# Two blocks with 32 experts on one core: the general path ahead of the last four experts, waits and parameter functions in other places, h seeded by TensorE

### What does this kernel compute?

```python
# block 1 (w_in, a gated recurrence, an LRU), then a mixture of experts
h = concat(meta, x)
h = h + mixer(rmsnorm(h, norm1_g), w_in, ...)
h = h + hier_moe(rmsnorm(h, norm2_g), w_group, ..., w_gate, w_up, w_down)   # 32 experts, 2 per token
x = rmsnorm(h, final_g)[:, N_META:]
# block 2
h = rmsnorm_2(x, norm1_g_2)
proj = h @ w_in_2            # q, k, v of three dilated attention groups, SGU, two gates
q = partial_rope(q, positions); k = partial_rope(k, positions)
o, lse = dilated_attention(q, k, v, window, dilation)
merged = gate_a * (attn @ w_proj_attn) + gate_b * (sgu @ w_proj_sgu)
x = x + merged @ w_out
x = x + (silu(h2 @ w_ffn_gate) * (h2 @ w_ffn_up)) @ w_ffn_down
return rmsnorm_2(x, final_g_2)
```

### What does the change do?

Four edits. The general path (all engines) moves from behind the last quad to ahead of it, with buffers of its own in a weight slot. In the first projection TensorE spreads both rstd rows after the first tile instead of after the second, and the wait for `classed` 1 moves behind the projection of unit 2 (and a second one stands ahead of unit 7). ScalarE's parameter functions go ahead of its first three evacuations, and VectorE makes their arguments earlier. TensorE copies three of the four parts of h into PSUM with an identity matmul while it waits for the routing; ScalarE copies the fourth only.

```diff
# sync: the same block moves from behind the loop to this place
             for m in range(MOE_UNITS):
+                if m == MOE_UNITS - QUNITS:
+                    sp.wait_ge(S("flag_set"), 1)
+                    over = sp.value_load(idx[0:1, 40:41], min_val=0, max_val=T)
+                    with sp.If(over > CAP):
+                        sp.wait_ge(S("unit_used"), MOE_UNITS - QUNITS)
...
# tensor
             for t in range(NT):
...
                 if t == 0:
                     turn_meta()
-                else:
                     spread_rstd(0)
+                    pe.wait_ge(S("x_scaled"), 2 * NT)
                     spread_rstd(1)
...
             logits(1, range(KC))
+            for t, half in ((0, 0), (0, 1), (1, 0)):
+                mm(bank[4 + 2 * t + half][:, :], ident[:, :], h[:, t, half * 512:(half + 1) * 512], start=True, stop=True)
             pe.wait_ge(S("chosen"), 1)
...
             for q in range(QUADS):
                 m = QUNITS * q
+                if q + 1 == QUADS:
+                    overflow()
                 pe.wait_ge(S("xgT_copied"), q + 1)
...
             combine((1,)).then_inc(S("combined"), 1)
-            over = pe.value_load(idx[0:1, 40:41], min_val=0, max_val=T)
-            with pe.If(over > CAP):
-                pe.wait_ge(S("raw_done"), 2)
...
             for n in range(11):
-                if n == 2:
-                    pe.wait_ge(S("classed"), 1)
-                if n == 9:
-                    pe.wait_ge(S("classed"), 2)
+                if n in (7, 9):
+                    pe.wait_ge(S("classed"), 1 if n == 7 else 2)
                 if n:
                     project_rows(take2(n), tiles, hn2c if n in (7, 8) else hn2)
...
+                if n == 2:
+                    pe.wait_ge(S("classed"), 1)
                 if 1 <= n <= 6:
                     turn_qk(n - 1)
# scalar
-            for t in range(NT):
-                act.wait_ge(S("norm_rstd"), 2 + t)
-                evac(v1[:, t, :], ACT.Copy, scale=stat[:, 16 + t:17 + t])
-            evac(v1[:, 2, :], ACT.Copy)
             act.wait_ge(S("log_args"), 1)
             A_(lbv, lbv, ACT.Exp).then_inc(S("param_acts"), 1)
             act.wait_ge(S("log_args"), 2)
             A_(m2sp, m2sp, ACT.Exp).then_inc(S("param_acts"), 1)
             act.wait_ge(S("param_acts"), 2)
             A_(m2sp, m2sp, ACT.Ln, bias=1.0).then_inc(S("param_acts"), 1)
+            for t in range(NT):
+                act.wait_ge(S("norm_rstd"), 2 + t)
+                evac(v1[:, t, :], ACT.Copy, scale=stat[:, 16 + t:17 + t])
+            evac(v1[:, 2, :], ACT.Copy)
...
-            for t in range(NT):
-                for half in range(2):
-                    last = A_(bank[4 + 2 * t + half][:, :], h[:, t, half * 512:(half + 1) * 512], ACT.Copy)
-            last.then_inc(S("h_held"), 1)
+            A_(bank[7][:, :], h[:, 1, 512:1024], ACT.Copy).then_inc(S("h_held"), 1)
...
# scalar and vector: overflow() ahead of the last quad, as on tensor
             for q in range(QUADS):
+                if q + 1 == QUADS:
+                    overflow()
```

More of the change, by code:

```diff
@@ L1 @@
+from collections import namedtuple
 from contextlib import ExitStack
@@ L75 @@
 ROWS = {"n1": 0, "n2": 1, "n4": 3}
+Bufs = namedtuple("Bufs", "xgT hT sel sw swT ysb sg")
 def whole(q, j):
@@ L226, in build, with bufs @@
         g2b = last_slot[:, KC * T:KC * T + D]
[L227 to L231, removed]
+        def bufs(o, ysb, sg):
+            return Bufs(o[:, 0:D].rearrange("p (c n) -> p c n", c=KC), o[:, D:D + DE].rearrange("p (k n) -> p k n", k=4),
+                        o[:, 1536:1792].rearrange("p (t e s) -> p t e s", t=NT, e=QE),
+                        o[:, 1792:2048].rearrange("p (t e s) -> p t e s", t=NT, e=QE),
+                        o[:, 2048:2304].rearrange("p (t n) -> p t n", t=NT), ysb, sg)
         hrow = h.rearrange("p t d -> p (t d)")
-        ysb = hrow[:, 0:D]
-        sg = hrow[:, D:D + DE]
+        main = bufs(arena, hrow[:, 0:D], hrow[:, D:D + DE])
+        over_bufs = bufs(last_slot, last_slot[:, 2304:2304 + D], last_slot[:, 2304 + D:2304 + D + DE])
         fgb = extra[:, UW - D:UW]
@@ L373, in _ @@
             for m in range(MOE_UNITS):
+                if m == MOE_UNITS - QUNITS:
[3 more added lines that the diff above has]
+                        sp.wait_ge(S("unit_used"), MOE_UNITS - QUNITS)
+                        with sp.Fori(0, PASSES - 1) as a:
+                            with sp.Fori(0, QUADS) as i:
+                                sp.wait_ge(S("over_y"), QUADS * a + i + 1)
+                                for j in range(8):
+                                    sp.dma_start(expert_dst(j, j), expert_unit(j, QE * i)).then_inc(S("over_landed"), 16)
+                                sp.wait_ge(S("over_gate_up"), QUADS * a + i + 1)
+                                for j in range(8, QUNITS):
+                                    sp.dma_start(expert_dst(j - 8, j), expert_unit(j, QE * i)).then_inc(S("over_landed"), 16)
+                        sp.wait_ge(S("over_y"), (PASSES - 1) * QUADS + 1)
                 s = MOE_SLOTS[m % NSLOT]
@@ L387, in _ @@
                 load_unit(s, m // QUNITS, m % QUNITS)
[L390 to L403, removed]
             for n, name in enumerate(B2_UNITS):
@@ L783, in expert, with gather @@
                 return w if n == 4 else w.rearrange("p e (k n) -> p e k n", k=2)
-            def gather(done):
+            def gather(done, o=main):
                 for k in range(KC):
@@ L789, in gather, with products @@
                         last = mm(bank[2 + k // 4][:, (k % 4) * P:(k % 4 + 1) * P], hfp[:, t, k, :],
-                                  sel[:, t].rearrange("p e s -> p (e s)"), start=(t == 0), stop=(t == NT - 1))
+                                  o.sel[:, t].rearrange("p e s -> p (e s)"), start=(t == 0), stop=(t == NT - 1))
                     if k % 4 == 3:
                         last.then_inc(S(done), 1)
-            def products(b, j, s):
+            def products(b, j, s, o=main):
                 w = expert(s, 2)
@@ L798, in products @@
                     for e in range(QE):
-                        last = mm(bank[b][e * CAP:(e + 1) * CAP, :], xgT[:, 2 * j + k, e * CAP:(e + 1) * CAP],
+                        last = mm(bank[b][e * CAP:(e + 1) * CAP, :], o.xgT[:, 2 * j + k, e * CAP:(e + 1) * CAP],
                                   w[:, e, k, :], start=(2 * j + k == 0), stop=(2 * j + k == KC - 1))
@@ L807, in products_of_four, with turn_hidden, turn_weights, combine @@
                     for e in range(QE):
-                        last = mm(bank[b][e * CAP:(e + 1) * CAP, :], xgT[:, k, e * CAP:(e + 1) * CAP],
+                        last = mm(bank[b][e * CAP:(e + 1) * CAP, :], main.xgT[:, k, e * CAP:(e + 1) * CAP],
                                   w[e][:, k, :], start=(k == 0), stop=(k == KC - 1))
                 return last
-            def turn_hidden():
+            def turn_hidden(o=main):
                 for k in range(4):
-                    last = tr(bank[0][:, k * P:(k + 1) * P], sg[:, k * P:(k + 1) * P], ident[:, :])
+                    last = tr(bank[0][:, k * P:(k + 1) * P], o.sg[:, k * P:(k + 1) * P], ident[:, :])
                 return last
-            def turn_weights():
+            def turn_weights(o=main):
                 for t in range(NT):
-                    last = tr(bank[1][:, t * P:(t + 1) * P], sw[:, t].rearrange("p e s -> p (e s)"), ident[:, :])
+                    last = tr(bank[1][:, t * P:(t + 1) * P], o.sw[:, t].rearrange("p e s -> p (e s)"), ident[:, :])
                 return last
-            def combine(halves=(0, 1)):
+            def combine(halves=(0, 1), o=main):
                 for t in range(NT):
                     for half in halves:
-                        last = mm(bank[4 + 2 * t + half][:, :], swT[:, t, :], ysb[:, half * 512:(half + 1) * 512],
+                        last = mm(bank[4 + 2 * t + half][:, :], o.swT[:, t, :], o.ysb[:, half * 512:(half + 1) * 512],
                                   start=False, stop=True, skip_group_check=True)
                 return last
-            def down(k, s):
+            def down(k, s, o=main):
                 w = expert(s, 4)
@@ L835, in down @@
                     for e in range(QE):
-                        last = mm(bank[2 + half][e * CAP:(e + 1) * CAP, :], hT[:, k, e * CAP:(e + 1) * CAP],
+                        last = mm(bank[2 + half][e * CAP:(e + 1) * CAP, :], o.hT[:, k, e * CAP:(e + 1) * CAP],
                                   w[:, e, half * 512:(half + 1) * 512], start=(k == 0), stop=(k == 3))
@@ L845, in down_of_four @@
                         for e in range(QE):
-                            last = mm(bank[2 + half][e * CAP:(e + 1) * CAP, :], hT[:, k, e * CAP:(e + 1) * CAP],
+                            last = mm(bank[2 + half][e * CAP:(e + 1) * CAP, :], main.hT[:, k, e * CAP:(e + 1) * CAP],
```

(144 more changed lines are left out.)

### What did one profiled run look like?

One profiled execution on the slowest core, in us unless ns is written; L12 is line 12 of the kernel. 1 busy time (PEld: TensorE's weight loads), 2 busy tenths in 40 slices (PEclk: granted clock), 3 DMA queues, 4 the chain that ended last, 5 costly groups with the idle time before them and its releaser, 6 DMA issues.

```text
span 1297.1 us, 12123 instructions
## 1 busy us (share of the span) xinstructions
PE 1101.8 (85%) x5320; PEld 692.1 (53%) x5320; DVE 261.6 (20%) x596; ACT 179.2 (14%) x350; POOL 16.2 (1%) x50
## 2 busy tenths in 40 slices
PE   7999999998766475656565689999999989999997
PEld 3789988855222231212121244444788658888643
DVE  2534443423100000000000141101452320000000
ACT  1322335002000000000000121111333010000000
POOL 1000000000000000000000000000000000000000
PEclk9999999998887787887787999999999989999999
DMA  9632336658999999999999972444314444453200
GB/s 347 215 131 95 131 130 259 259 219 354 428 428 428 427 428 428 427 428 427 428 427 415 386 281 95 169 146 162 130 66 130 130 129 147 150 175 130 98 17 16
DMA packets 89807, 318.31 MB, mean 245 GB/s; under 512 B 8852, under 2 KB 34568, under 8 KB 79000
## 3 DMA queue, kind: packets, MB, share of 16 engines
q1 hardware_dynamic: 81840, 314.58, 62.3%
q10 hardware_dynamic: 7912, 2.92, 0.9%
HBM read 316.44 MB, written 1.05 MB: 245 GB/s over the span
## 4 chain that ended last, share of the span: by engine, by line
PE 69%; DMA 24%; DVE 2%; SPq 2%; ACTq 1%; ACT 1%; issue 1%; POOL 0%; POOLq 0%
DMA arena<-in_w_gate 23%; PE bank L1107 12%; PE bank L557 11%; PE bank L566 11%; PE bank L740 5%; PE bank L733 5%; PE bank L808 5%; PE bank L996 4%; PE bank L1088 2%; PE bank L721 2%; SPq L321 2%; PE bank L957 1%; PE bank L602 1%; DMA ring<-in_w_down 1%; PE bank L653 1%; PE bank L799 1%
## 5 line engine op out<-in xcount | busy, mean ns | idle before, releaser
L808 PE MATMUL bank<-arena 128*32 128x512 f32 x336 | 125.8, 727 | 50.8 <-DMA ring<-in_w_up 50.8
L557 PE MATMUL bank<-arena,ring 128*128 128x256 f32 (+1 forms) x704 | 157.4, 384 | 1.6 <-ACT arena L1159 1.6
L1107 PE MATMUL bank<-arena,ring 128*128 128x256 f32 x704 | 154.6, 383 | 0.8 <-DVE arena L1426 0.8
L557 PEld LDWEIGHTS bank<-arena,ring 128*128 128x128 f32 x704 | 133.5, 191 | 24.5 <-issue 4.2
L1107 PEld LDWEIGHTS bank<-arena,ring 128*128 128x128 f32 x704 | 135.4, 192 | 20.0 <-DVE arena L1426 1.2
L566 PE MATMUL bank<-ring,arena 128*128 128x512 f32 x320 | 140.4, 598 | 3.8 <-DVE arena L1947 3.8
L808 PE MATMUL bank<-ring,arena 128*32 128x512 f32 x448 | 125.8, 725 | 0.0
L808 PE MATMUL bank<-extra,arena 128*32 128x512 f32 x112 | 62.4, 721 | 63.5 <-DMA arena<-in_w_gate 63.5
L566 PEld LDWEIGHTS bank<-ring,arena 128*128 128x128 f32 x320 | 60.9, 192 | 78.3 <-issue 74.1
L846 PE MATMUL bank<-arena 128*32 128x512 f32 x224 | 62.1, 717 | 37.7 <-DMA arena<-in_w_down 37.2
L808 PEld LDWEIGHTS bank<-arena 128*32 128x32 f32 x336 | 30.4, 131 | 96.2 <-issue 96.2
(11 more groups left out here) (308 smaller groups left out, 986.2 us busy)
## 6 DMA issues: line engine op xcount, KB each, us to landing
ring<-in_w_in SPq DMA_DIRECT2D x26, 2048.0 KB, 9.3
ring<-in_w_gate SPq DMA_DIRECT2D x16, 2048.0 KB, 40.2
arena<-in_w_up SPq DMA_DIRECT2D x16, 2048.0 KB, 35.4
ring<-in_w_up SPq DMA_DIRECT2D x16, 2048.0 KB, 44.3
arena<-in_w_down SPq DMA_DIRECT2D x14, 2048.0 KB, 35.4
ring<-in_w_down SPq DMA_DIRECT2D x14, 2048.0 KB, 39.5
extra<-in_w_gate SPq DMA_DIRECT2D x8, 2048.0 KB, 34.5
arena<-in_w_gate SPq DMA_DIRECT2D x8, 2048.0 KB, 48.3
```

The costliest lines, as they stand in the source:

```text
L557: last = mm(b[:, 0:n], w3(s, KC)[:, k, m * P:(m + 1) * P], hn[:, k, lo:lo + n], start=(k == 0), stop=(k == KC - 1))
L808: last = mm(bank[b][e * CAP:(e + 1) * CAP, :], xgT[:, k, e * CAP:(e + 1) * CAP], w[e][:, k, :], start=(k == 0), stop=(k == KC - 1))
L1107: last = mm(b[:, q * T:(q + 1) * T], w3(su, 2 * KC)[:, KC * q + k, (c % 2) * P:(c % 2 + 1) * P], hn2[:, k, :], start=(k == 0), stop=(k == ...
```

### How fast was the old version?

| | |
|---|---|
| median of 3 runs | 1299.56 us |
| the profiled execution | 1299.1 us, span 1297.1 us |
| PE busy | 1101.8 us (85%) |
| DVE busy | 261.6 us (20%) |
| ACT busy | 179.2 us (14%) |
| mean granted clock of TensorE | 0.926 |
| DMA | 318.31 MB, 245 GB/s over the span |
| chain that ended last | PE 69%, DMA 24%, DVE 2% |

### What was expected?

Three stretches were taken as bound by TensorE's order of work, the expert stage by weight transfers. The terms 3.9 + 1.2 + 5.4 + 2.0 + 3.8 = 16.3 us gave 1299.6 - 16.3 = 1283.3 us, range 1277 to 1291.

### Did it help?

The edit saved 1.2% of the run time.

The kernel after took 1285.03 us (median of 4 runs, 1284.01 to 1285.72), the kernel before beside it 1300.38 us. The ratio is 0.9881, with a 95% interval of 0.9868 to 0.9894: 15.35 us faster. The profiled executions span 1297.1 us before and 1282.0 us after, 15.1 us apart. The mean granted clock of TensorE rose from 0.926 to 0.932.

The account below looks back on a forecast made before the run.

Parts of the forecast that it names:

- The general path: Behind the last combine: removing TensorE's flag-and-jump stop saves 5.4 us, and about 2.0 us if the clock stays up.
- first term: First block's front: TensorE's waits of 2.3 us for VectorE and 1.6 us for ScalarE's sigmoid should go, 3.9 us.
- a gain in front reaches the end: First block to expert stage: front gains count because the 13th expert load waits for the first expert product.
- The seeds: Routing wait before the first gather: three copies of h on TensorE keep it busy, saving 1.2 us.
- The mechanism: First gather: TensorE kept busy during routing, so the gather's 6.15 us moves towards the next one's 3.77 us.
- the warning that they end late: While TensorE waits for routing: the copies of h may end a little late; no size given.
- The next weights: Behind the moved general path: the weights of the next unit should land just in time.
- The wait for class-ordered rows: Second block: the 3.8 us wait, now behind a 13.7 us projection that doesn't read the rows, should vanish.
- The rival of a lower clock: 540 us of TensorE-bound work behind the experts: clock granted 3.5% less, costing 19 us, near 1302 us; slower chance 0.02.

### Why was the prediction right in its total, and wrong in its first term?

**Main cause of the result.** Of the 15.1 us between the two traces, 13.8 are two stops of TensorE taken away, between the blocks and at the start of the second, with the slow clock behind each. Moving the general path ahead of the last four experts gives 8.2 us in the trace; made alone in the kernel before it took 9.7 us off (1290.5 us). Moving the wait for the class-ordered rows behind a projection that doesn't read them gives 5.6 us. No run made or undid that edit by itself; but with the path moved and this wait left in place the stretch took 34.5 us, and with either the front edits or the TensorE copies of h undone it stayed at 28.8 us, as in the kernel after, so no other edit accounts for it. The copies of h add 1.7 us, the front takes 1.5 us back, and 1.1 us lie in the rest of the second block, where nothing was changed: the eight kernels took between 502.3 and 503.5 us there, so they are not shown to be a gain of the change.

**The first term failed.** The prediction gave 3.9 us to the front (the first block's projections): the rstd spreads ahead of the second projection, and parameter functions out of ScalarE's chain, so that TensorE's waits of 2.3 and 1.6 us vanish. The first wait did vanish. The second grew to 5.0 us, and the front cost 1.5 us. The failing step is that the parameter functions were what made the sigmoids late. Between them and the sigmoids stand five issues of small router-weight DMAs, and these ended at 47.4 us when they began at 34.3 us and at 47.5 us when they began at 29.9 us. The chain of the kernel before already showed them, as 5.55 and 5.27 us of ScalarE's sequencer in one piece each, ahead of the sigmoids. With both front edits undone the kernel took 1284.3 us, the same within the noise; with them in place and the issues moved to 212 us, where ScalarE idles, it took 1276.7 us and TensorE had no wait left between 26 and 262 us. So these issues were what held the front. What the two front edits give by themselves is not shown, since no run moved the issues without them: the 2.3 us wait is there in the three kernels without the rstd edit and in none of the five with it, but whether the sigmoids would have been late from the parameter functions alone is open. With edits and moved issues together the first block's out-projection ends 6.7 us earlier than before, of which 1.3 us lie in the first 16 matmuls of the kernel, whose time differs between kernels with the same front.

**That a gain in front reaches the end** was right: with the router-weight issues moved to 212 us the first expert product came 9.6 us earlier than in the kernel after, and the time fell by 8 us. The stretch from the first expert product to the second-last column group of the last down product takes 416.8 to 417.3 us in all eight traces.

**The seeds** (three copies of h moved from ScalarE to TensorE, to keep it busy ahead of the first gather) were given 1.2 us and gave 1.7 in the two traces; the kernel after with them undone took 1287.8 us, 2.8 more, and in its trace the stretch from the out-projection to the first expert product was 2.5 us longer. The mechanism held here (gather 3.84 instead of 6.15 us), and so did the warning that they end late: counted from the end of the out-projection, the routing's first matmul came 1.4 us later. In one of the five kernels with the seeds the gather still took 5.41 us, so the gain is not a constant.

**The general path** was given 5.4 us for the stop and 2.0 for the clock over the next four matmuls, and gave 8.2. The missing 0.8 us are the eight transposes behind the four matmuls, which had also run slow (1.71 us, then 0.87). The next weights came in time, as forecast: the four matmuls start at 736.07 us, right where the combine ends. The flag's read put back alone, without the jump, cost nothing (1283.9 us), so "the flag and the jump" should have read "the jump".

**The wait for class-ordered rows** was given 3.8 us and gave 5.6: the wait went, and the projection behind it dropped from 15.6 to 13.7 us. The prediction counted the clock behind the one stop and forgot it behind the other.

**The rival of a lower clock** did not come: over the last 510 us the granted clock is 0.99 in both kernels.

That the total was met so closely, 16.3 us forecast and 15.4 measured, is partly luck. The front's error of 5.4 us was offset by 3.1 us of terms taken too small (0.5 for the copies of h, 0.8 for the path, 1.8 for the class-ordered rows) and by the 1.1 us in the rest of the second block, which no edit accounts for.

### What carries over to other kernels?

When an engine's wait ends with another engine's work, read what that engine's sequencer did just before; if it was issuing DMAs, try those issues where it idles before moving the arithmetic around them. A stop of TensorE can cost more than its length, by the slow clock behind it: here 5.42 us cost 8.2, and 3.8 us cost 5.6, while behind waits of 1.2 to 1.6 us at 49 us the clock stayed up. A jump over a rarely used path belongs where the engine waits for something long anyway, and a semaphore wait belongs right ahead of the first reader.

### What did the runs show of the hardware?

**Issues that end together.** ScalarE's four router-weight issues took 12.4 us from 34.95 us in the kernel before and 17.0 us from 30.55 us in the kernel after, with the DMA engines at a share of 1.09 there (27 to 49 us) and 346 GB/s moved. In the six kernels that issue them there they began between 28.5 and 35.4 us and all ended between 47.4 and 47.7 us, the longest after 19.2 us. Issued at 57 us, in a stretch (52 to 60 us) whose DMA share was 0.39 before and 0.17 after, they took 8.4 us. At 213 us they took 8.1 us, with 263 GB/s and a share of 0.91 over these 8 us. The first takes 0.7 us, and the next activation of ScalarE's program starts only when the last is through (47.54 us behind 47.50 in the kernel after). That the large loads hold them back fits the first three of these times and not well the fourth; why they end at 47.5 us wherever they begin stays open.

**The jump.** TensorE stood 5.42 us behind its last combine with the read and the jump there, and not at all with the read alone. The Trainium skill says in "Runtime: NRT & Kernel Launch", section "Instruction fetch mechanics", that a taken branch to a target outside the fetched pages "forces a DMA fetch of the target page before execution can continue". The runs agree as far as they go: the stop needs the jump. That it is a fetch, no trace here shows. Ahead of the last four experts the same read and jump are hidden, since TensorE's wait for weights there is 10.8 us with them (the kernel before with the path moved alone) and 11.0 us without them (the kernel before).

**The clock after a stop.** Behind waits for ScalarE at about 49 us of 1.2, 1.3 and 1.6 us the granted clock of 49 to 52 us was 1.00; behind 5.0, 5.6 and 7.2 us it was 0.52, 0.50 and 0.50. A shorter wait could cost it too: behind the 2.3 us for VectorE ahead of 29.45 us in the kernel before the granted clock of 27 to 34 us was 0.76, against 1.00 in the kernel after, and the 16 matmuls right behind took 2.81 us instead of 1.90. The Trainium skill's "TensorE: Matmul & The Clock Gate", Part 1, names the same two levels and lets idling lead to the lower one, and the traces agree: it was 0.50, the lower level, behind the stops of 5.4, 5.6 and 7.2 us.
